# Rotations on GpSimd in operations over four tiles instead of one, and two blocks of VectorE work swapped

## What was changed

Two edits. On GpSimd the loop over the tiles of a group goes: the product with the sine, the product with the cosine and the sum are each one operation over the whole group (128x4x272 for three groups, 128x1x272 for the first), with the tables broadcast over the tiles. In the delta rule the planned time of one VectorE piece of chunk 2 (the scaled keys `kb` and `kd`, the decay matrix `D` and `qd`) goes from 109.4 to 109.0. Between the two lies the planned time 109.3 of the level-2 update of chunk 1 (lines 703 and 707), so the piece of chunk 2 now stands ahead of that update in VectorE's order.

```diff
@@ -335,13 +335,13 @@
     def on_gpsimd(pool):
         for r, (x, _) in enumerate(turned):
+            w = x.shape[1]
+            swapped = m.rope_tmp[:, 0:w, :]
             pool.wait_ge(S["rope_swapped"], 64 * (r + 1) + 16)
-            for j in range(x.shape[1]):
-                swapped, tile = m.rope_tmp[:, j, :], x[:, j, :]
-                nc.gpsimd.tensor_tensor(swapped, swapped, m.sin[:, :], ALU.mult)
-                nc.gpsimd.tensor_tensor(tile, tile, m.cos[:, :], ALU.mult)
-                pool.drain()
-                nc.gpsimd.tensor_tensor(tile, tile, swapped, ALU.add)
+            nc.gpsimd.tensor_tensor(swapped, swapped, m.sin[:, :].unsqueeze(1).to_broadcast([P, w, T]), ALU.mult)
+            nc.gpsimd.tensor_tensor(x, x, m.cos[:, :].unsqueeze(1).to_broadcast([P, w, T]), ALU.mult)
+            pool.drain()
+            nc.gpsimd.tensor_tensor(x, x, swapped, ALU.add)
             pool.drain().then_inc(S["rope_out"], 1)
@@ -662,7 +662,7 @@
         nc.vector.tensor_scalar(b.D[0:n, :, 0:n], b.D[0:n, :, 0:n], 0.0, None, ALU.min)
         dve.drain().then_inc(S[f"d_dif{s}"], 1)
-        yield step_time(c, 1) + (1.4 if c == 2 else 1.0)
+        yield step_time(c, 1) + 1.0
         dve.wait_ge(S[f"d_decay{s}"], i)
```

## The program it belongs to

```python
def apply_rope(x, cos, sin):
    half = x.shape[-1] // 2
    rot = jnp.concatenate([-x[..., half:], x[..., :half]], -1)
    shape = (1, cos.shape[0]) + (1,) * (x.ndim - 3) + (cos.shape[-1],)
    return (x * cos.reshape(shape) + rot * sin.reshape(shape)).astype(x.dtype)
...
    q, k, v, g, beta = (chunks(t) for t in (q, k, v, g, beta))
    q = q * dk ** -0.5
    gc = jnp.cumsum(g, axis=-1)
...
    decay = jnp.exp(jnp.where(tril, gc[..., :, None] - gc[..., None, :], -jnp.inf))
    kb = k * beta[..., None]
    lower = jnp.where(strict, jnp.einsum('bnhid,bnhjd->bnhij', kb, k) * decay, 0.0)
    eye = jnp.eye(CHUNK, dtype=q.dtype)
    tmat = lax.linalg.triangular_solve(eye + lower, jnp.broadcast_to(eye, lower.shape),
                                       left_side=True, lower=True, unit_diagonal=True)
```

## The kernel as it stood

| | |
|---|---|
| median of 3 runs | 2334.77 us (2334.29 to 2336.61) |
| profiled execution: own time / span | 2336.61 us / 2334.7 us |
| PE (TensorE matmul) busy | 2144.6 us, 92% |
| DVE (VectorE) busy | 799.9 us, 34%, 1944 instructions |
| ACT (ScalarE) busy | 512.2 us, 22% |
| POOL (GpSimd) busy | 64.6 us, 3%, 84 instructions |
| granted TensorE clock, mean | 0.971 of full speed |

### Profiler output for the unedited kernel

The page is one execution under the profiler, slowest core; times in us unless marked ns, Lnnn a source line. Parts: engine busy times, 40 slices in busy tenths (PEclk is TensorE's granted clock), DMA queues, the critical chain, the costliest instruction groups (busy, mean ns, idle before and its releaser), DMA issues. The chain is left out here.

```text
span 2334.7 us, 34572 instructions
## 1 busy us (share of the span) xinstructions
PE 2144.6 (92%) x13364; PEld 1646.9 (71%) x13364; DVE 799.9 (34%) x1944; ACT 512.2 (22%) x1187; POOL 64.6 (3%) x84
## 2 busy tenths in 40 slices
PE   7999989778998989778989999999999899999998
PEld 6777766445777766445757777888878577788887
DVE  3464153234465244223253323111124533221112
ACT  2313331003323431004224311100022252201000
POOL 0230000000230000000000000000000000000000
PEclk9989999999999999999999999999999999999999
DMA  6321569994321469996540434334444314343341
GB/s 219 98 91 38 228 273 386 426 424 146 122 92 38 171 276 388 424 425 226 144 153 21 161 91 129 142 144 157 166 106 144 108 67 150 109 149 139 144 144 54
DMA packets 155376, 415.22 MB, mean 178 GB/s; under 512 B 36210, under 2 KB 49756, under 8 KB 130668
## 3 DMA queue, kind: packets, MB, share of 16 engines
q1 hardware_dynamic: 155244, 413.42, 47.9%
HBM read 407.54 MB, written 1.05 MB: 175 GB/s over the span
## 5 line engine op out<-in xcount | busy, mean ns | idle before, releaser
L2200 PE MATMUL bank<-hT,W 128*128 128x256 f32 (+1 forms) x1440 | 328.0, 383 | 6.9 <-ACT b_gates L2350 5.9
L2200 PEld LDWEIGHTS bank<-hT,W 128*128 128x128 f32 (+1 forms) x1440 | 268.5, 190 | 53.8 <-issue 13.6
L265 PE MATMUL bank<-hT,W 128*128 128x272 f32 (+1 forms) x1056 | 262.5, 405 | 14.8 <-PEq L1774 7.6
L265 PEld LDWEIGHTS bank<-hT,W 128*128 128x128 f32 (+1 forms) x1056 | 203.0, 195 | 64.6 <-issue 18.8
L3204 PE MATMUL bank<-hT,W 128*128 128x256 f32 x1024 | 223.6, 379 | 0.0
L3220 PE MATMUL bank<-u_hid,W 128*128 128x256 f32 x1024 | 223.3, 379 | 0.0
L3204 PEld LDWEIGHTS bank<-hT,W 128*128 128x128 f32 x1024 | 194.6, 190 | 27.3 <-issue 1.0
L3220 PEld LDWEIGHTS bank<-u_hid,W 128*128 128x128 f32 x1024 | 194.6, 190 | 26.5
L1531 PE MATMUL bank<-W,e_hs 128*32 128x256 f32 x1664 | 106.9, 417 | 40.8 <-DMA W<-in_w 38.3
L1531 PEld LDWEIGHTS bank<-W,e_hs 128*32 128x32 f32 x1664 | 58.1, 120 | 91.5 <-DMA W<-in_w 44.0
L3280 DVE TENSOR_TENSOR hT<-hT,bank 128x256 f32<-128x256 f32 x128 | 53.9, 421 | 166.5 <-PE bank L3220 166.5
(11 more groups left out here) (570 smaller groups left out, 2674.6 us busy)
## 6 DMA issues: line engine op xcount, KB each, us to landing
W<-in_w SPq DMA_DIRECT2D x104, 1024.0 KB, 16.7
W<-in_w_in SPq DMA_DIRECT2D x38, 2048.0 KB, 8.6
e_Wd<-in_w SPq DMA_DIRECT2D x64, 1024.0 KB, 14.2
W<-in_w_up SPq DMA_DIRECT2D x16, 2048.0 KB, 8.8
W<-in_w_down SPq DMA_DIRECT2D x16, 2048.0 KB, 7.7
e_w_ahead<-in_w SPq DMA_DIRECT2D x20, 1024.0 KB, 13.4
W<-in_w_out SPq DMA_DIRECT2D x8, 2048.0 KB, 8.2
W<-in_mem_w_kv SPq DMA_DIRECT2D x4, 2048.0 KB, 12.2
```

The lines of the kernel that those rows point to most:

```text
L265: mm = nc.tensor.matmul(bank[0:rows, 0:T], w[:, k, c0:c0 + rows], m.hT[:, k, :], start=(k == 0), stop=(k == KT - 1))
L2200: mm = nc.tensor.matmul(o[0:n, 0:S2], w[:, k, a:a + n], m.hT[:, k, :], start=(k == 0), stop=(k == KT - 1))
```

## Measured

The edit cost 0.84% of the run time.

The changed kernel takes 2355.65 us (median of 4 runs, 2352.1 to 2358.24), beside 2335.69 us before: a ratio of 1.0084, 95% interval 1.0068 to 1.0099, or 20.0 us more.

The account below looks back on a forecast made before the run. TensorE was taken to bound the first block's mixers. Per layer 5, 3 and 3 us make 11, or 22 in both; existing waits swallow a few, the reordering adds about zero: +19, hence 2354 us, range 2338 to 2367.

Parts of the forecast that it names:

- GpSimd is not waited for: Mixers of the first block: third heavy group ends near 158 us, attention logits needing it start at 170.5; no TensorE wait.
- The lock, read from the kernel before: VectorE operations with two SBUF inputs cannot pass a running GpSimd operation; each meeting costs up to 2.9 us.
- First group: First heavy GpSimd group: two of four small VectorE operations each await a whole long one, delaying L652; +5 us per layer.
- Second group: Second heavy GpSimd group: VectorE's chain to L704, at 129.2 us, falls behind the long addition; +3 us per layer.
- Third group: Third heavy GpSimd group: VectorE's chain to L653, at 155.1 us, falls behind the long addition; +3 us per layer.
- Existing waits swallow 3 us: Both layers together: waits already there absorb a few us of the 22, leaving +19.
- The swapped blocks: VectorE reordering: TensorE stalls about 2.2 us at 167.6, then meets a shorter wait at 180.8, formerly 2.39; about zero.

## Looking back

### Why the prediction was right, and where its terms were off

**Main cause.** In each group of four tiles the rotations on GpSimd became three operations of 2.45 us, start to start, where there had been twelve of about 0.72. A VectorE operation with two inputs in SBUF that meets a running GpSimd operation ends only just behind it: the product at line 652 took 2.81 us instead of 1.10, the products at lines 688 and 690 took 2.5 us each instead of 0.8. TensorE waited for their results. With the longer GpSimd operations alone the kernel took 2354.89 us, a ratio of 1.0079 to the kernel before, against 1.0084 for the whole change; with only the two VectorE blocks swapped it took 2333.48 us, ratio 0.998. With GpSimd operations over two tiles the ratio was 1.0028. In the changed kernel with the product at line 652 (that of chunk 1) moved ahead of the long operations, and GpSimd untouched, it was 1.0029.

**GpSimd is not waited for.** The prediction set aside GpSimd's own path, since TensorE needs the last rotated tensor some 12 us after it is ready. That holds: in the changed kernel it is ready at 162.83 us and needed at 182.91. GpSimd's busy time, forecast to fall hardly at all, fell by 12.5 us of 64.6, and the kernel became slower by 20.0 us. An engine with slack set the time by what it kept another engine from doing.

**The lock, read from the kernel before.** A 16x64 subtraction on VectorE that took 0.83 us and ended just behind a GpSimd operation carried the forecast. The length of the new operations was put at 2.9 us and measured 2.45. The Trainium skill, page "SBUF — State Buffer", section "SBUF: two separate sides", says that the pair of ports which the two engines share is held for the whole instruction and that the other engine fully blocks; these traces agree, with 0.8, 1.4 and 2.5 us for the same pair of operations beside GpSimd operations over one, two and four tiles (0.76, 1.3 and 2.5 us). The same page of the Trainium skill names two SBUF inputs of the VectorE operation as a condition; here too an operation with one input from PSUM (line 671) ran in 0.68 us beside a GpSimd operation, before and after.

**First group, forecast +5 us in a layer.** It cost 4.7 and 5.4 us, but by another sum than forecast, so that the agreement is luck. The forecast had two of four small VectorE operations (line 675) wait for a whole long operation each. One did: it took 2.52 us, and the four together 3.01 instead of 1.74, which is 1.3 us more. The product behind them, at line 652, met the third GpSimd operation, 1.7 us more. That makes the 3.0 us by which TensorE's wait grew, from 0.41 to 3.39 us; in layer 1 it grew by 2.7. The rest, 1.7 us in layer 0 and 2.7 in layer 1, is the clock, a term that the prediction left out: behind the longer wait in layer 0 the granted clock was 0.79 for 8 us, where it had been 1.00, and a pair of 128x512 products took 2.05 us instead of 1.10. With the longer GpSimd operations alone the same 1.7 us came behind a wait of 3.28 us; with the product moved ahead the wait was gone and the projection behind it took 3.83 us as before, not 4.43.

**Second group, forecast +3.** It cost 2.3 and 3.9 us, which is the right size, by a longer chain than forecast. The prediction had VectorE's chain fall behind one long operation, the addition. In layer 0 two of its operations met a long one, line 688 the product with the cosine and line 690 the addition, and each took 1.7 us more; in layer 1 it was lines 686 and 688, with 2.3 and 2.5 us. In layer 0 about 1 us of these 3.4 came back, as three later VectorE operations that had met short GpSimd operations before (2.05 us together) now met none (1.07 us).

**Third group, forecast +3.** Mis-sized: it cost 1.2 and 1.0 us. The product that TensorE waits for came when the last GpSimd operation had only 1.5 us to run (the product began at 161.37, the operation ended at 162.83), so it took 2.00 us instead of 1.00. What is left of the GpSimd operation when the VectorE operation arrives is the price; the prediction took nearly the full length. In layer 0 even the 1.2 us came back soon after, with a granted clock of 0.72 over 12 us where it had been 0.59.

**Existing waits swallow 3 us.** The prediction took these 3 us off a sum of 22 for both layers. The waits did not swallow them: where TensorE already waited for VectorE beside the three groups, its waits grew, by 3.0, 2.3 and 1.1 us in layer 0. The four terms measured, over both layers, are 10.1 (first group), 6.2 (second), 2.2 (third) and 1.2 (swapped blocks), together 19.7 us, and the timed difference is 20.0. The forecast of 19 us more came out because the third group, too large by 3.8 us over the two layers, made up for the allowance of 3 and for most of what the swapped blocks cost.

**The swapped blocks, forecast about zero.** The swap puts one block of VectorE's work ahead of an update that TensorE needs. In the changed kernel this stretch cost 1.7 us in layer 0 and -0.5 us in layer 1; with the swap alone 2.1 and -0.5 us; with VectorE's order left as it was and only the GpSimd operations longer 1.4 and -0.1 us. So the 1.7 us are not all the swap's. The stall that was foreseen at 2.2 us was 2.07 us with the swap alone and 3.98 us in the changed kernel, where TensorE comes to it 6.8 us later than with the swap alone and VectorE's result 8.7 us later; the wait of 2.39 us behind it went in both. What the prediction left out here is again the clock. Over the 19 us from the start of the stall the granted clock was 0.73 (1.00 for 14 us of the same work before), and TensorE's lag against the kernel before grew from 6.6 to 14.2 us; but the projection behind the old wait then ran in 3.93 us instead of 5.62, and with that wait gone 4.2 us came back.

### What to carry to other kernels

In this kernel, merging small GpSimd operations into long ones saved 12.5 us of work on an engine that nobody waits for, and lengthened each hold on VectorE. If VectorE feeds the bottleneck with operations that have two SBUF inputs, many short GpSimd operations are the better form, and the free moments are those when VectorE reads PSUM or idles. To price such a change, look in the trace for VectorE operations that end just behind a GpSimd one, and count for each only what is left of the GpSimd operation when they arrive. Moving one VectorE operation out of the overlap gave back 12.3 of the 20.0 us, so it is worth looking at the order before the length.

### What was not expected of the hardware

A wait of TensorE can cost more than its length: growing one from 0.41 to 3.39 us brought a granted clock of 0.79 for 8 us, worth 1.7 us more, and growing its counterpart in layer 1 from 0.81 to 3.47 us was worth 2.7 us more. It need not: when the wait at the third group of layer 0 grew from 1.43 to 2.52 us, the granted clock around it was 0.72 and not 0.59, and 1.3 us came back. The clock also moved the time where no code differs: in the second block the profiled execution of the changed kernel was 4.4 us faster than that of the kernel before, and the swap alone measured 0.2% faster although its mixers take 1.4 us longer. A difference of that size can't be put down to an edit from one trace.
